# Expert rows requested in rounds of sixteen, and a table stage with sixteen dot products in a run

**Profile.** The page is one execution under the profiler, slowest core; times in us unless marked ns, Lnnn a source line. Parts: engine busy times, 40 slices in busy tenths (PEclk is TensorE's granted clock), DMA queues, the critical chain, the costliest instruction groups (busy, mean ns, idle before and its releaser), DMA issues. The chain is left out here.

```text
span 3266.6 us, 37520 instructions
## 1 busy us (share of the span) xinstructions
PE 2555.7 (78%) x10823; PEld 1493.7 (46%) x10823; DVE 2298.7 (70%) x5574; ACT 617.0 (19%) x1136; POOL 1846.2 (57%) x1833
## 2 busy tenths in 40 slices
PE   7779987575566633554463999999999999999994
PEld 1355654374455421322231555555555555555552
DVE  0189898359999994865772767676776777676776
ACT  1022212121222211222221111111111111111113
POOL 0077868006555454665663756676665666566661
PEclk9889998797888866776776999999999999999997
DMA  9500003127777678888989999999999999999994
GB/s 342 225 1 0 0 0 141 58 74 294 287 254 288 248 249 299 329 329 331 349 316 356 401 373 404 388 395 405 376 405 381 406 376 405 378 405 380 402 404 167
DMA packets 291086, 949.22 MB, mean 291 GB/s; under 512 B 29773, under 2 KB 67201, under 8 KB 288440
## 3 DMA queue, kind: packets, MB, share of 16 engines
q0 software_dynamic: 185376, 675.36, 54.3%
q1 hardware_dynamic: 105624, 272.80, 22.0%
HBM read 904.77 MB, written 43.28 MB: 290 GB/s over the span
## 5 line engine op out<-in xcount | busy, mean ns | idle before, releaser
L1769 PE MATMUL s_dense_ps<-hT_d,uT 128*128 128x384 f32 x2048 | 683.3, 487 | 0.0
L1778 PE MATMUL y_dense_ps<-v_tile,coef_dense 128*128 128x512 f32 x1536 | 680.5, 592 | 1.5 <-DVE coef_dense L1834 1.5
L858 POOL DMA_INDIRECT slots_d<-in_expert_v,wanted_d x384 | 483.6, 1259 | 221.5 <-DVE dots_d L866 122.9
L858 POOL DMA_INDIRECT slots_d<-in_expert_u,wanted_d x384 | 435.2, 1133 | 280.1 <-DVE y_all L886 169.7
L886 DVE SCALAR_TENSOR_TENSOR y_all<-slots_d,coef_d,y_all 128x1024 f32<-128x1024 f32 x384 | 497.4, 1295 | 29.6 <-DVE coef_dense L1834 13.4
L1769 PEld LDWEIGHTS s_dense_ps<-hT_d,uT 128*128 128x128 f32 x2048 | 380.1, 191 | 238.7 <-issue 2.0
L866 DVE CUSTOM_DVE_ANT_0 slots_d<-slots_d,h_d 128x1024 f32<-128x1024 f32 x384 | 447.2, 1223 | 35.9 <-DMA h_d<-h_scratch 20.5
L1778 PEld LDWEIGHTS y_dense_ps<-v_tile,coef_dense 128*128 128x128 f32 x1536 | 281.9, 190 | 308.7 <-issue 306.1
L963 POOL DMA_INDIRECT slots_r<-in_expert_u,wanted_r x128 | 175.5, 1371 | 182.6 <-PE y_ps L1027 148.4
L1727 ACT COPY uT<-uT_ps 128x512 f32<-128x512 f32 x256 | 149.4, 583 | 673.3 <-PE uT_ps L1761 673.3
L1834 DVE TENSOR_TENSOR coef_dense<-act_sb,g_tile 128x384 f32<-128x384 f32 x128 | 71.6, 560 | 261.1 <-ACT act_sb L1737 261.1
(11 more groups left out here) (216 smaller groups left out, 3079.0 us busy)
## 6 DMA issues: line engine op xcount, KB each, us to landing
u_tile<-in_expert_u SPq DMA_DIRECT2D x128, 512.0 KB, 9.9
v_tile<-in_expert_v SPq DMA_DIRECT2D x128, 512.0 KB, 7.8
table_scratch<-part SPq DMA_DIRECT2D x4, 6144.0 KB, 19.6
g_tile<-table_scratch SPq DMA_DIRECT2D x64, 384.0 KB, 10.2
w_ada_sb<-in_w_ada SPq DMA_DIRECT2D x8, 2048.0 KB, 13.2
w_out_sb<-in_w_ada SPq DMA_DIRECT2D x4, 2048.0 KB
w_proj<-in_w_in SPq DMA_DIRECT2D x4, 2048.0 KB, 11.2
w_proj<-in_w_query SPq DMA_DIRECT2D x4, 2048.0 KB, 15.2
```

Source lines behind the costliest of these rows:

```text
L858: pool.indirect_dma_start(self.slots[:, j, :], None, table, bass.IndirectOffsetOnAxis(ap=self.wanted[:, p, j:j + 1], axis=0)).then_inc(sel ...
L1769: ins = pe.matmul(s_ps[:, :], uT[:, s % 2, t, :], hT[:, t, :], start=(t == 0), stop=(t == DT - 1))
L1778: ins = pe.matmul(y_ps[d][i][:, :], coef[:, s % 2, d * P:(d + 1) * P], v_tile[:, s % RING, i * BANK:(i + 1) * BANK], start=first, stop=last)
```

**Old kernel.**

| quantity | value |
|---|---|
| median time | 3269.84 us |
| time of the profiled execution | 3268.27 us |
| its span | 3266.6 us |
| TensorE busy | 2555.7 us (78%) |
| VectorE busy | 2298.7 us (70%) |
| GpSimd busy | 1846.2 us (57%) |
| gathers and other software-dynamic DMA | 675.36 MB |
| direct (hardware-dynamic) DMA | 272.80 MB |
| DMA rate in the slices from 1307 to 1715 us (inside the table stage) | 329, 329, 331, 349, 316 GB/s |
| DMA rate in the slices from 1797 to 2123 us (dense stage) | 401, 373, 404, 388 GB/s |

**Task.**

```python
D_MODEL = 1024; SEQ = 1024; N_EXPERTS = 128 * 128; PEER_HEADS = 8; TOPK = 16; TOKEN_BLOCK = 128

# eidx, gates: per token 8 heads x 16 chosen experts and their softmax weights
def apply_block(args):                       # one block of 128 tokens
    hb, eb, gb = args
    u = expert_u[eb]                         # 128 rows of 1024 per token
    act = jax.nn.gelu(jnp.einsum('thkd,td->thk', u, hb)) * gb
    return jnp.einsum('thk,thkd->td', act, expert_v[eb])

y = lax.map(apply_block, ...)                # 8 blocks of 128 tokens
```

**Change tried.** GpSimd's order of requests, for the routing stage and for the table stage, becomes: all 16 u slots of a round, then all 16 v slots. In the table stage the loops are unrolled; VectorE runs the 16 dots of a round in one run and then the one-hots of 48 tokens; there are eight buffers for one-hots in place of four, read straight from the turned tile rather than from a copy of a chunk; and TensorE puts the four combines of a round after the second, fourth, sixth and ninth four of the same round's twelve. The output is staged in the input tile that has been used up.

```diff
-    def issue_round(self, pool, n, p, more):
-        self.issue(pool, self.u, n, p, 1)
-        self.issue(pool, self.v, n, p, 0)
-        if more:
-            self.stage(pool, n + 1, 1 - p)
-            self.issue(pool, self.u, n + 1, 1 - p, 0)
-        self.issue(pool, self.v, n, p, 1)
...
+        with pool.Fori(0, HEADS // 2) as pair:
             for p in range(2):
+                self.stage(pool, pair * 2 + p, p)
+                self.issue(pool, self.u, pair * 2 + p, p)
+                self.issue(pool, self.v, pair * 2 + p, p)
...
+        QUADS = NCHUNK * NQ // HEADS
+        COMBINE_AFTER = (1, 3, 5, 8)
+        WEIGH_AFTER = 1
-        OH = 4
+        OH = 8
-        now = sb("now", [P, 3, CHUNK])
-        y_sb = sb("y_sb_t", [P, D])
+        y_sb = ga.h[:, 0, :]
...
+            for n in range(HEADS):
+                ga.gelu(act, n, 0)
+                for j in range(TOPK // 2):
+                    ga.diagonal(act, n, j)
+                ga.gelu(act, n, 1)
+                for q in range(QUADS):
+                    take_quad(n * QUADS + q)
+                    if q - 1 in COMBINE_AFTER[0:2]:
+                        k = 2 + COMBINE_AFTER.index(q - 1)
+                        for j in range(4 * k, 4 * k + 4):
+                            ga.diagonal(act, n, j)
...
+            for n in range(HEADS):
+                for q in range(QUADS):
+                    quad(n * QUADS + q)
+                    if q in COMBINE_AFTER:
+                        ga.combine(pe, n, COMBINE_AFTER.index(q), y_ps, first=(n == 0), last=(n == HEADS - 1))
...
+            for n in range(HEADS):
+                for j in range(TOPK):
+                    ga.dot(dve, n, j)
+                    if j == 3 * TOPK // 4 - 1:
+                        ga.weigh(dve, n, 0)
+                for q in range(QUADS):
+                    for t in range((n * QUADS + q) * QUAD, (n * QUADS + q + 1) * QUAD):
+                        hots(t)
+                    if q == WEIGH_AFTER - 1:
+                        ga.weigh(dve, n, 1)
```

More of the change, by code:

```diff
@@ L953, in stage, with issue @@
         pool.wait_ge(self.staged, n + 1)
-    def issue(self, pool, table, n, p, half=0):
+    def issue(self, pool, table, n, p):
         free = self.slot_free if table is self.u else self.u_used
-        for j in range(half * self.width, (half + 1) * self.width):
+        for j in range(TOPK):
             pool.wait_ge(free, n * TOPK + (j + 1))
@@ L965, in issue @@
                                     ).then_inc(self.landed[j], 16)
-    def issue_round(self, pool, n, p, more):
-        self.issue(pool, self.u, n, p, 1)
-        self.issue(pool, self.v, n, p, 0)
-        if more:
-            self.stage(pool, n + 1, 1 - p)
-            self.issue(pool, self.u, n + 1, 1 - p, 0)
-        self.issue(pool, self.v, n, p, 1)
     def issue_block(self, pool):
         pool.wait_ge(self.relaid, 8 * 16)
-        self.stage(pool, 0, 0)
-        self.issue(pool, self.u, 0, 0, 0)
-        with pool.Fori(0, HEADS // 2 - 1) as pair:
+        with pool.Fori(0, HEADS // 2) as pair:
             for p in range(2):
-                self.issue_round(pool, pair * 2 + p, p, True)
-        for p in range(2):
-            self.issue_round(pool, HEADS - 2 + p, p, p == 0)
+                self.stage(pool, pair * 2 + p, p)
+                self.issue(pool, self.u, pair * 2 + p, p)
+                self.issue(pool, self.v, pair * 2 + p, p)
     def dot(self, dve, n, j):
@@ L1454, in table_block @@
         NQ = CHUNK // QUAD
-        UNITS = HEADS // NCHUNK
-        HALVES = 2 * UNITS
-        NQH = NQ // HALVES
-        OH = 4
+        QUADS = NCHUNK * NQ // HEADS
+        COMBINE_AFTER = (1, 3, 5, 8)
+        WEIGH_AFTER = 1
+        OH = 8
         ga = QuarterGather(ctx, nc, "t", expert_u[0], expert_v[0])
@@ L1478, in table_block @@
         by_pair_ready = sem("by_pair_ready")
-        now_ready = sem("now_ready")
         hot_ready = sem("hot_ready")
@@ L1487, in table_block @@
         block = ctx.enter_context(nc.Block())
[L1489 to L1496, removed]
         @block.sync
@@ L1501, in _ @@
             ga.load_h(sp, h_dram[1])
[L1502 to L1506, removed]
+            for c in range(NCHUNK):
+                sp.wait_ge(quad_taken, (c + 1) * NQ + 2)
+                sp.dma_start(table_dram[c], part[:, c % 2, :, :]).then_inc(part_stored[c % 2], 16)
             sp.wait_ge(y_copied, 1)
@@ L1526, in _, with take_quad @@
             act.sem_inc(part_stored[1], 16)
-            def take_quad(c0, c, k):
-                act.wait_ge(hot_used, (c0 + c) * CHUNK + ((k + 1) * QUAD + OH))
+            def take_quad(w):
+                c, k = w // NQ, w % NQ
+                act.wait_ge(hot_used, w * QUAD + (QUAD + OH))
                 if k == 0:
[L1531 to L1545, removed]
+                    act.wait_ge(part_stored[c % 2], 16 * (c // 2 + 1))
+                to = part[:, c % 2, :, k * QUAD:(k + 1) * QUAD].rearrange("p a t -> p t a")
+                act.copy(to, table_ps[w % 2][:, :, :]).then_inc(quad_taken, 1)
+            for n in range(HEADS):
[9 more added lines that the diff above has]
+                            ga.diagonal(act, n, j)
         @block.tensor
@@ L1557, in _, with quad @@
                 pe.transpose(pair_ps[:, 2, :], gates[:, NB - NDENSE + d, :], ident[:, :]).then_inc(pairs_turned, 1)
-            def quad(c0, c, k):
+            def quad(w):
                 for q in range(QUAD):
-                    t = (c0 + c) * CHUNK + (k * QUAD + q + 1)
-                    pe.wait_ge(hot_ready, t)
+                    t = w * QUAD + q
+                    pe.wait_ge(hot_ready, t + 1)
                     if q == 0:
[L1565 to L1580, removed]
+                        pe.wait_ge(quad_taken, w + 1)
+                    pe.matmul(table_ps[w % 2][:, q, :], hot2[:, t % OH, :], hot1[:, t % OH, :], start=True, stop=True
+                              ).then_inc(hot_used, 1)
+            for n in range(HEADS):
[3 more added lines that the diff above has]
+                        ga.combine(pe, n, COMBINE_AFTER.index(q), y_ps, first=(n == 0), last=(n == HEADS - 1))
         @block.vector
@@ L1597, in _, with hots @@
             dve.wait_ge(by_pair_ready, NDENSE)
[L1598 to L1618, removed]
+            def hots(t):
+                dve.wait_ge(hot_used, t + 1)
+                dve.tensor_scalar(hot1[:, t % OH, :], keys[:, :], by_pair[:, 0, t:t + 1], by_pair[:, 2, t:t + 1],
+                                  ALU.is_equal, ALU.mult)
+                dve.tensor_scalar(hot2[:, t % OH, :], keys[:, :], by_pair[:, 1, t:t + 1], None,
+                                  ALU.is_equal).then_inc(hot_ready, 1)
+            for n in range(HEADS):
+                for j in range(TOPK):
+                    ga.dot(dve, n, j)
[6 more added lines that the diff above has]
+                        ga.weigh(dve, n, 1)
             dve.wait_ge(ga.slot_free, (HEADS + 1) * TOPK)
```

**Effect.** New time over old: 0.9775, so faster.

The kernel after takes 3195.4 us, the median of four runs (3192.98 to 3198.22), against 3268.95 us of the kernel before in the same comparison: a ratio of 0.9775, 95% interval 0.9759 to 0.979, or 73.6 us less. The profiled execution has a span of 3191.2 us, 75.4 us less than the 3266.6 us before.

The account below looks back on a forecast made before the run. The prediction took the table stage's loop of gathers as the bound, with the DMA engines next. Rounds going from 59.5 to an estimated 53 us save 6.5 us eight times, 52 us, giving 3218 us, range 3190 to 3256.

Parts of the forecast that it names:

- A round is set by the loop of gathers: Table stage: u rows, dots, v rows and combines free slots before GpSimd's next u requests; a round takes 59.5 us.
- Whole rounds keep the transfers queued, and the combines come later behind their v rows: Table stage: up to sixteen transfers stay queued and combines come behind their v rows, so most of the wait should go.
- The DMA engines are the next limit, 49 us a round at 404 GB/s: Table stage: 16.8 MB of gathers and half a store, 19.9 MB a round, take 49 us at the dense stage's rate.
- 45.3 us: Table stage: time GpSimd's 32 requests of a round need, at 971 and 1285 ns and 0.3 us between them.
- 53 us a round, since the store still delays one round in two: Table stage: estimated round after the change, saving 6.5 us eight times, 52 us.
- Routing should not move, as VectorE sets its pace: Routing stage: no change in time, since VectorE sets the pace and u rows still land before their dots.
- The way to the other side: Table stage: dots wait for u rows beside the store, one-hots hold combines; 62 us a round, 3290 us; slower 0.11.

**Why the prediction was right in direction and short in size.**

The prediction was 3218 us (3190 to 3256), 52 us less; measured were 3195.4 us, 73.6 us less, near the low end of that range.

- **A round is set by the loop of gathers.** This held. GpSimd's waits for slots in the table stage fell from 98.8 to 17.2 us, TensorE's waits for v rows from 187.8 to 10.6 us and VectorE's waits behind it from 120.9 to 13.9 us, and two rounds went from 118.9 to 96.2 us.
- **Whole rounds keep the transfers queued, and the combines come later behind their v rows.** Both were named, and the runs show that it takes both. The order of requests by sixteen put into the kernel before took 3272.67 us, a ratio of 0.9997: nothing. The new engine order with the old requests by halves took 3280.61 us, 1.0019: no gain either.
- **The main cause** is that the order by sixteen is joined with combines that stand in their own round, ahead of the next round's dots. In the kernel before, the last combines of a round stood among the next round's first table products. With the new order alone, one of them came 27.7 us after its neighbour, held by one-hots behind dots that waited for u rows, and the next u request waited 21.37 us for it. With the combines in their own round but VectorE by halves as before, 61 of the 73.6 us stayed (ratio 0.9813). The run of sixteen dots, with the earlier combines that it allows, gave the other 12 or so; four in place of eight one-hot buffers made no difference that can be told (0.9784 against 0.9775). Where within the round the combines stand counts as well: with one after each of the first four fours of table products, where TensorE waited 31.7 us for v rows in place of 10.6, some 26 us were lost (0.9855). The unrolled loops and the dropped copy of a chunk were not tried alone; the copy ran four times for 0.45 us each and no wait stood before it.
- **The DMA engines are the next limit, 49 us a round at 404 GB/s.** The figure came out: two rounds in the middle of the stage take 96.2 us, 48.1 each, at 413 GB/s and a DMA share of 1.02. That the DMA engines alone are the limit did not: with all stores put behind the rounds, which takes 3.1 of the 19.9 MB out of a round, six rounds still took 286.1 us in place of 287.2. GpSimd's requests with their gaps fill 94% of those rounds with the stores and 98% without, 45 to 47 us a round, so they are a second limit close beside the first. The prediction had them at 45.3 us, 45.7 by its own figures (16 of 0.971 us, 16 of 1.285 and 32 gaps of 0.3), and named only the DMA engines.
- **The step that was mis-sized: "53 us a round, since the store still delays one round in two".** The stage takes 396.6 us for eight rounds, less than 50 us each with its start and end, not 424. The 4 us a round that were added for a delay by the store did not appear: with three stores among them six rounds took 287.2 us, without any 286.1, so a store is hidden. Before, rounds of 66.8 and 51.8 us alternated, 15 us more beside a store; after, rounds next to each other take 49.1 and 47.1 us, and the one with the store is the shorter. Most of the gain of a pair is therefore in the round with the store.
- **What it did not name:** the stage's end gives back 6.9 us, since the last 6 MB store is no longer under way during the last combines. The 81.0 us that the stage gains is cut to 75.4 us in the span by this and by small differences.
- **Routing should not move, as VectorE sets its pace.** This held. The kernel before with the new order of requests, which routing shares, begins the table stage's requests at 1264.41 us, the kernel before at 1264.66. GpSimd's waits in routing change their releaser, 68.1 us by TensorE and 82.4 by VectorE's dots in place of 148.4 by TensorE. VectorE is busy for 355 of the 412 us ahead of the table stage, 357 before, and its dots wait 1.8 us for u rows, as before.
- **The way to the other side**, that the dots of a run wait for u rows beside the store and the one-hots then hold the combines, did occur in its first half: six such waits of 36.7 us in all, 10.7 at the longest. It did not turn the result: VectorE has some 41 us of work in a round of 48, and GpSimd's requests waited 4.6 us in all for dots and 17.2 us for combines.

**What to carry to other kernels.**

In a loop of gathers through a fixed set of slots, count two distances: how many requests lie between the one that fills a slot and the one that reuses it, and how much other work stands, in each engine's program order, ahead of the step that frees it. Lengthening one alone can give nothing, as here (0.9997 and 1.0019), while both together gave 2.25%. If the freeing step stands behind work that waits for the next round's data, a deeper order of requests can merely move the wait: here, with the order alone, TensorE's waits for v rows fell from 187.8 to 74.3 us, while GpSimd's for slots stayed at 100.2 us. And a large store need not be added to the loop as a delay: beside requests that filled 94% of the time, three stores of 6 MB made six rounds 1.1 us longer.

**What the runs showed of the hardware.**

Gathers of 4 KB rows and a store together ran at 413 GB/s over two rounds in the middle of the stage, with a DMA share of 1.02, a little above the 404 to 406 GB/s of the dense stage's best slices. The Trainium skill, "DMA: Bandwidth & Descriptors", section "Where 436 GB/s comes from", puts the HBM limit of a core at about 358 GB/s, half of a stack's 716, says that it binds between HBM and SBUF, and gives 435 as the ceiling of the fabric. This trace, with one core running, stands above the first figure at 413 GB/s and below the second, and the measurement decides.

A request for expert rows takes about 0.94 us, and sometimes about twice that while VectorE runs dots. In the kernel after, 33 of the 98 requests of the table stage that run beside a dot take over 1.5 us, and none of the other 158 does. GpSimd's timeline in a run of dots that began at 1515.98 us:

```profile
1517.05 0.95 POOL L961 DMA_INDIRECT slots_t<-in_expert_u,wanted_t  x1 [0.30 <-issue]
1518.31 1.99 POOL L961 DMA_INDIRECT slots_t<-in_expert_u,wanted_t  x1 [0.30 <-issue]
1520.60 1.99 POOL L961 DMA_INDIRECT slots_t<-in_expert_v,wanted_t  x1 [0.30 <-issue]
1522.90 1.98 POOL L961 DMA_INDIRECT slots_t<-in_expert_v,wanted_t  x1 [0.30 <-issue]
```

The requests from 1518.31 to 1524.9 us take 1.98 to 1.99 us, and the kernel before has the same during its dots. The Trainium skill, "SBUF — State Buffer", section "SBUF: two separate sides", describes a port pair that VectorE and GpSimd lock against each other for a whole instruction, also for a VectorE operation with two inputs in SBUF against a GpSimd operation that reads SBUF; the dots have two such inputs. The trace agrees in part: 1.99 against 0.95 us, and only beside dots, but most requests beside dots are not longer. That the port is the cause was not tried here.
